# Expert rows of a product-key retrieval handled one by one instead of by pairs

## The chip, the cores and the metric

One core of a Trainium2 chip runs the whole program. The metric is the device time of one execution in microseconds; for the kernel before it is the median of three runs.

## The reference

Two layers of a hybrid diffusion block over 256 context and 256 latent tokens of width 1024, all in float32. Each layer mixes tokens (pooling, gated linear attention, latent attention, a gated merge), then retrieves experts (PEER). The change touches only the retrieval:

```python
t1, i1 = lax.top_k(s1, PEER_TOPK)
t2, i2 = lax.top_k(s2, PEER_TOPK)
...
top, j = lax.top_k(cand, PEER_TOPK)
eid = jnp.take_along_axis(cid, j, axis=-1)
g = jax.nn.softmax(top, axis=-1).astype(xs.dtype)
a = jax.nn.gelu(jnp.einsum('nd,nhjd->nhj', xs, u[eid]), approximate=False)
return jnp.einsum('nhj,nhjd->nd', g * a, v[eid])
```

Each token has 8 heads with 16 experts each. An expert is a row of `u` and a row of `v`, 1024 floats each.

## The kernel before

The work stands in four **passes** of token mixing: pass 0 (layer 0, context), pass 1 (layer 0, latent), pass 2 (layer 1, context, only the keys, values and states that latents read) and pass 3 (layer 1, latent). Passes 0, 1 and 3 end in `queries`, which computes the key scores, and each of these three has a **group** of 256 expert rows; pass 2's output for context is not needed. A group is 2 tiles of 128 tokens, each 8 units (heads) of 16 rows. A **row** J is one expert of one head for the 128 tokens of a tile. There are 768 rows. Group 0's rows stand beside pass 1, group 1's beside pass 2, and group 2's have nothing beside them but the last queries and the final norm.

One row goes through these steps:

- POOL (L1968) gathers `u` and `v` of its 128 experts, 128 x 2048 floats, into slot J % 6 of `ring`. It waits for `row_used`: the row six back must be done.
- DVE (L1494) takes the dot product of 128x1024 with the token, into `dots`. Between the first 8 rows of a unit it also takes the steps of the next unit's top-k (`choose`).
- ACT takes the gelu (L997, for the two rows of a pair at once), the product with the softmax weight (L1000) and a 128x64 diagonal (L1007), for each row.
- PE (L452) multiplies the diagonal with the `v` half of the slot in four 64-row matmuls, added up in banks 6 and 7, and increments `row_used`.

The mixing is matmuls by weight quads of 1 MB (`quad`, `project`, `mm`, all at L438), loaded by SP. A quad is mostly 16 matmuls of 256 columns. Pass 1 uses three slots for quads, since the ring is taken by rows; pass 3 has seven.

Where a row stands between the matmuls of a pass is decided when the program is built. `Plan` keeps a clock: a load or gather takes PER_LOAD of the DMA after those ahead of it and lands LANDS later. `breathe(hole)` is called after each piece of a pass, and emits rows as long as the next row's landing + LAG is within its clock plus half of `hole`, and below `limit`. `emit` (L470) writes the row's matmuls on PE, moves the clock, and asks for the gather six rows on. Linear attention calls `breathe(3.0)` ahead of each of its units (L652); `breathe()` has a hole of 0; beside a pass, `limit` is the end of the group. ACT and DVE follow PE's places: `rows_before` writes a row ahead of the eviction that it was emitted before. All engines work in the order written. What no `breathe` has taken by the end of a pass, `rows_until` writes there.

```python
            self.free = max(self.free, t) + PER_LOAD
            landings.append(self.free + LANDS)
...
                for u in range(len(units) + 1):
                    if u < len(units):
                        breathe(3.0)
                        intra(u)
```

Of the kernel before, what the change touches and what calls it, by code (L numbers as in the profile page):

```python
# [54 lines left out]
GROUP_PAIRS = GROUP_ROWS // 2  # L55
TILE_PAIRS = TILE_ROWS // 2
UNIT_PAIRS = PTOP // 2
# [5 lines left out]
PER_LOAD, LANDS, LAG = 2.5, 2.0, 5.0  # L63
# [6 lines left out]
TURN_FROM, TURN_EVERY, TURN_LAG = 24, 4, 2  # L70
# [83 lines left out]
def build(nc, d, cnt, logs):  # L154
# [6 lines left out]
    with ctx:  # L161
# [167 lines left out]
        def first_pair(g):  # L329
            return g * GROUP_PAIRS  # L330

        def turns_at(m):

            return first_pair(GROUPS - 1) + TURN_FROM + m * TURN_EVERY

        def tile_end(k):

            return (k + 1) * TILE_PAIRS + 4

        def rows_beside(p):  # L340

            return 0 if p.beside is None else first_pair(p.beside + 1)

        def rows_of_queries(g, q):

            return first_pair(g) + (2 * q + 1 if q < 3 else UNITS) * UNIT_PAIRS

        def reached(n, now, deep):

            if n % TILE_PAIRS == 0:  # L350
                deep = 1
            return placed.get(n - deep, (0, 0.0))[0] <= now
# [31 lines left out]
        def _(pe):  # L384
# [55 lines left out]
            def row_pair(n):  # L440
                for J in (2 * n, 2 * n + 1):
                    k, first = J // TILE_ROWS, J % TILE_ROWS == 0
                    if first and J:
                        for g in range(2):
                            pe.wait_ge(*at("evicted", "acc", k - 1, g))

                    pe.wait_ge(S["diag_ready"], J + 1)
                    for h in range(2):
                        out = slice(h * BLK, (h + 1) * BLK)
                        for g in range(2):  # L450
                            mine = slice(g * BLK, (g + 1) * BLK)
                            x = nc.tensor.matmul(acc[g][out, :], diag[mine, J % 4, :],  # L452
                                                 ring[mine, J % RING, D + h * 512:D + (h + 1) * 512],
                                                 start=first, stop=J % TILE_ROWS == TILE_ROWS - 1, skip_group_check=True)
                    x.then_inc(S["row_used"], 1)
# [14 lines left out]
            def emit(n):  # L470
                landing = plan.row(2 * n + 1)
                placed_now[n] = (len(job_log), landing)
                plan.now = max(plan.now, landing + LAG) + 0.2
                row_pair(n)
                if n % TILE_PAIRS == 1 and n // TILE_PAIRS in (1, 2, 3):
                    tile_sum(n // TILE_PAIRS - 1)
                if n == 5 * TILE_PAIRS + 3:
                    token_sums(0)
                for J in (2 * n, 2 * n + 1):
                    plan.now += 0.95  # L480
                    if (J + RING) // GROUP_ROWS == J // GROUP_ROWS:
                        plan.gather()
                cur["next"] = n + 1
# [438 lines left out]
            for p in PASSES:  # L922
# [24 lines left out]
                else:  # L947
                    cur["pace"] = 0.0
                    rows_until(first_pair(p.beside + 1))
# [15 lines left out]
            rows_until(first_pair(GROUPS))  # L965
# [1158 lines left out]
```

## Time and profile before

| what | value |
|---|---|
| median of 3 runs | 3447.25 us (3441.25 to 3448.82) |
| the profiled execution's own time | 3441.62 us |
| its span | 3439.5 us |
| mean granted TensorE clock | 0.895 of full |
| PE, DVE, ACT, POOL busy | 2810.3, 1919.4, 1111.6, 853.5 us |
| DMA | 1071.76 MB, of it 805.36 MB on the queue of the gathers |

Times in rows are microseconds from the start of the span. A slice digit is a busy share in tenths. A matmul of this program has two records in the trace, so a quad's 16 matmuls are x32. PE's ends are modelled.

### The profile page before, as it was taken

Reading aid. Unit: us, or ns where it says so; the run is one execution under the profiler, and the core shown is the slowest. Engines: PE = TensorE matmul, PEld = TensorE weight load, DVE = VectorE, ACT = ScalarE, POOL = GpSimd, SP = SyncE. Lnnn points to the kernel's source line nnn. Section 1 sums busy time; section 2 is a strip of 40 time slices with the busy share of each in tenths; the row PEclk is TensorE's granted clock in tenths of the full one; section 3 lists DMA queues with packets and bytes.
Section 4 is the critical chain, followed back from the end, with each engine's and each line's share of the span. In section 5 each row is a group of like instructions: output and inputs, shape, how many; then the busy total and the mean of one; then the engine's idle time right before and its main releaser. Section 6 shows DMA issues by size and latency. Waiting matters only on the chain.

```text
span 3439.5 us, 40717 instructions
## 1 busy us (share of the span) xinstructions
PE 2810.3 (82%) x15162; PEld 1750.6 (51%) x15162; DVE 1919.4 (56%) x4582; ACT 1111.6 (32%) x3213; POOL 853.5 (25%) x772
## 2 busy tenths in 40 slices
PE   8999998989888999888775555699999986655555
PEld 6777887655545666564431111278788841211111
DVE  4564764566676556456676766422300256666665
ACT  2232002343574455323533232232310123323222
POOL 0000001234332333223344444200000034444443
PEclk9999999999999999999898776899999987776776
DMA  8264764989998999879999999733144299999998
GB/s 327 99 208 148 289 239 169 369 339 373 373 358 329 417 421 420 336 299 371 404 372 420 415 412 412 308 111 110 57 152 151 73 376 414 411 419 403 411 415 335
DMA packets 151780, 1071.76 MB, mean 312 GB/s; under 512 B 16668, under 2 KB 19356, under 8 KB 23200
## 3 DMA queue, kind: packets, MB, share of 16 engines
q0 software_dynamic: 110592, 805.36, 57.8%
q1 hardware_dynamic: 40992, 263.82, 20.5%
q8 instruction: 120, 1.97, 0.2%
q14 instruction: 76, 0.62, 0.0%
HBM read 1068.06 MB, written 1.05 MB: 311 GB/s over the span
## 4 chain that ended last, share of the span: by engine, by line
PE 51%; DMA 26%; DVE 12%; ACT 6%; issue 3%; POOL 2%; SPq 0%; DVEq 0%; POOLq 0%; ACTq 0%
PE bank L438 38%; DMA ring<-in_experts,eid 25%; PE bank L452 11%; DVE ring L1494 5%; POOL ring L1968 2%; ACT topk_work L1007 1%; ACT topk_work L1000 1%; DMA ring<-in_quads 1%; ACT topk_work L997 1%; ACT L997 1%; DVE state L1729 1%; PE bank L465 1%; PE bank L687 0%; DVE topk_work L1464 0%; PE bank L568 0%
## 5 line engine op out<-in xcount | busy, mean ns | idle before, releaser
L1968 POOL DMA_INDIRECT ring<-in_experts,eid x768 | 853.3, 1111 | 2563.2 <-PE bank L452 1284.2
L452 PE MATMUL bank<-ring,topk_work 64*64 64x512 f32 x6144 | 975.0, 763 | 557.6 <-ACT topk_work L1007 544.3
L1494 DVE CUSTOM_DVE_ANT_0 ring<-ring,h2tok 128x1024 f32<-128x1024 f32 x768 | 937.4, 1225 | 589.1 <-DMA ring<-in_experts,eid 574.9
L452 PEld LDWEIGHTS bank<-ring,topk_work 64*64 64x64 f32 x6144 | 234.7, 158 | 1185.5 <-ACT topk_work L1007 878.3
L997 ACT ACTIVATE topk_work<-topk_work 128x2 f32<-128x2 f32 x384 | 78.0, 203 | 1139.9 <-DVE topk_work L1494 1132.6
L438 PE MATMUL bank<-h_even,weights 128*128 128x256 f32 (+1 forms) x1280 | 293.2, 388 | 4.4 <-ACT h_even L1080 4.0
L438 PEld LDWEIGHTS bank<-h_even,weights 128*128 128x128 f32 (+1 forms) x1280 | 240.9, 190 | 60.8 <-issue 22.8
L438 PE MATMUL bank<-h_odd,weights 128*128 128x256 f32 (+1 forms) x1008 | 228.3, 382 | 0.0
L1007 ACT ACTIVATE topk_work<-const,topk_work 128x64 f32<-128x64 f32 x768 | 225.6, 341 | 0.2 <-ACT topk_work L1000 0.2
L438 PEld LDWEIGHTS bank<-h_odd,weights 128*128 128x128 f32 (+1 forms) x1008 | 187.5, 189 | 49.9 <-issue 23.8
L1000 ACT ACTIVATE topk_work<-topk_work 128x1 f32<-128x1 f32 x768 | 184.6, 287 | 12.6
L438 PE MATMUL bank<-h_even,ring 128*128 128x256 f32 x736 | 163.6, 381 | 1.3 <-DVE h_odd L1752 1.1
L438 PEld LDWEIGHTS bank<-h_even,ring 128*128 128x128 f32 x736 | 138.9, 190 | 23.9 <-issue 5.0
L997 ACT ACT_TABLE_LOAD x100 | 128.3, 1283 | 22.3 <-DVE topk_work L1494 20.7
L1392 DVE COPY ab<-bank 128x256 f32<-128x256 f32 x92 | 38.7, 421 | 161.3 <-PE bank L438 161.3
L1054 ACT ACTIVATE ab<-bank 128x256 f32<-128x256 f32 x88 | 32.5, 383 | 266.1 <-PE bank L438 266.1
L438 PE MATMUL bank<-weights,h_even 128*128 128x256 f32 x512 | 114.5, 382 | 0.0
L438 PEld LDWEIGHTS bank<-weights,h_even 128*128 128x128 f32 x512 | 96.6, 191 | 19.7 <-issue 7.1
L1624 DVE SCALAR_TENSOR_TENSOR scores<-ring,scores 128x512 f32<-128x512 f32 x154 | 103.4, 747 | 0.0
L438 PE MATMUL bank<-ab,ring 128*128 128x256 f32 x448 | 99.1, 380 | 1.8 <-DVE ab L1883 1.3
L438 PE MATMUL bank<-ab,weights 128*128 128x256 f32 x416 | 94.7, 382 | 1.3 <-DVE ab L1883 1.3
L438 PEld LDWEIGHTS bank<-ab,ring 128*128 128x128 f32 x448 | 84.9, 190 | 14.0 <-DVE ab L1883 1.6
(252 smaller groups left out, 3243.6 us busy)
## 6 DMA issues: line engine op xcount, KB each, us to landing
weights<-in_quads SPq DMA_DIRECT2D x151, 1024.0 KB
ring<-in_quads SPq DMA_DIRECT2D x84, 1024.0 KB, 4.9
ring<-in_experts,eid POOLq DMA_INDIRECT x768
weights<-in_quads SPq DMA_DIRECT2D x6, 768.0 KB
ring<-in_quads SPq DMA_DIRECT2D x6, 768.0 KB, 4.5
weights<-in_quads SPq DMA_DIRECT2D x12, 256.0 KB
xT<-in_xT SPq DMA_DIRECT2D x2, 1024.0 KB, 11.7
out<-state SPq DMA_DIRECT2D x4, 256.0 KB, 5.3
```

The costliest lines, as they stand in the source:

```text
L438: return nc.tensor.matmul(out, lhsT, rhs, start=first, stop=last, **kw)
L452: x = nc.tensor.matmul(acc[g][out, :], diag[mine, J % 4, :], ring[mine, J % RING, D + h * 512:D + (h + 1) * 512], start=first, stop=J % TI ...
L465: x = nc.tensor.matmul(b[:, c * P + h * BLK:c * P + (h + 1) * BLK], sums(k, h)[:, c * P:(c + 1) * P], ident[:, g * BLK:(g + 1) * BLK], sta ...
L997: nc.scalar.activation(gel[:, m:m + 2], dots[:, par, j:j + 2], ACT.Gelu).then_inc(S["act_gelu"], 1)
L1000: nc.scalar.activation(gelw[:, m + c:m + c + 1], gel[:, m + c:m + c + 1], ACT.Copy, scale=wts[:, par, j + c:j + c + 1]).then_inc(S["act_ge ...
L1007: nc.scalar.activation(diag[:, (J + c) % 4, :], ident_blk, ACT.Copy, scale=gelw[:, m + c:m + c + 1]).then_inc(S["diag_ready"], 1)
L1054: x = nc.scalar.activation(out, b, ACT.Copy, scale=1.0 if scale is None else scale)
L1392: v.tensor_copy(out, b).then_inc(*mark(DVE_EV, ("evicted",) + key))
L1494: v.tensor_tensor_reduce(row, row, h2tok[:, u // UNITS % 2, :], 1.0, 0.0, ALU.mult, ALU.add, dots[:, u % 2, j:j + 1]).then_inc(S["dot_done ...
L1624: x = v.scalar_tensor_tensor(out=part[:, s, :], in0=w[:, kk, :], scalar=cT[:, c, s:s + 1], in1=part[:, s, :], op0=ALU.mult, op1=ALU.add)
L1729: x = v.scalar_tensor_tensor(out=state[:, dd, h, :], in0=state[:, dd, h, :], scalar=decay[:, u % 3, h, cc:cc + 1], in1=b[:, (h % 2) * DV:( ...
L1968: pool.indirect_dma_start(ring[:, J % RING, :], None, d["experts"], bass.IndirectOffsetOnAxis(eid[:, u % 2, j:j + 1], 0)).then_inc(gathere ...
```

## The change

A row is written by itself on PE, ACT and DVE. ACT takes one gelu of 128x1, one product and one diagonal for each row, and waits for one dot product. The planner emits single rows: it looks at the landing of row J instead of the pair's second, moves its clock by 0.1 + 0.95 for a row instead of 0.2 + 2 x 0.95 for a pair, and LAG is 4.0 instead of 5.0. Counts in pairs become counts in rows. Tile sums, turns and the next unit's softmax are placed at the matching rows. `breathe` and its calls keep their holes. The diff, cut to its core:

```diff
-GROUP_PAIRS = GROUP_ROWS // 2
-TILE_PAIRS = TILE_ROWS // 2
-UNIT_PAIRS = PTOP // 2
 RING = 6
 BANKS = 6
 FIXED, EXTRA = 3, 4
 
 
-PER_LOAD, LANDS, LAG = 2.5, 2.0, 5.0
+PER_LOAD, LANDS, LAG = 2.5, 2.0, 4.0
 LEAD_CHOICE = 10.0
 
 
 BESIDE, PACE = 0.1, 1.0
 DIAG_LAG = 3.0
 
-TURN_FROM, TURN_EVERY, TURN_LAG = 24, 4, 2
+TURN_FROM, TURN_EVERY, TURN_LAG = 48, 8, 4
...
-            def row_pair(n):
-                for J in (2 * n, 2 * n + 1):
-                    k, first = J // TILE_ROWS, J % TILE_ROWS == 0
-                    if first and J:
-                        for g in range(2):
-                            pe.wait_ge(*at("evicted", "acc", k - 1, g))
-
-                    pe.wait_ge(S["diag_ready"], J + 1)
-                    for h in range(2):
-                        out = slice(h * BLK, (h + 1) * BLK)
-                        for g in range(2):
-                            mine = slice(g * BLK, (g + 1) * BLK)
-                            x = nc.tensor.matmul(acc[g][out, :], diag[mine, J % 4, :],
-                                                 ring[mine, J % RING, D + h * 512:D + (h + 1) * 512],
-                                                 start=first, stop=J % TILE_ROWS == TILE_ROWS - 1, skip_group_check=True)
-                    x.then_inc(S["row_used"], 1)
+            def row(J):
+
+                k, first = J // TILE_ROWS, J % TILE_ROWS == 0
+                if first and J:
+                    for g in range(2):
+                        pe.wait_ge(*at("evicted", "acc", k - 1, g))
+
+                pe.wait_ge(S["diag_ready"], J + 1)
+                for h in range(2):
+                    out = slice(h * BLK, (h + 1) * BLK)
+                    for g in range(2):
+                        mine = slice(g * BLK, (g + 1) * BLK)
+                        x = nc.tensor.matmul(acc[g][out, :], diag[mine, J % 4, :],
+                                             ring[mine, J % RING, D + h * 512:D + (h + 1) * 512],
+                                             start=first, stop=J % TILE_ROWS == TILE_ROWS - 1, skip_group_check=True)
+                x.then_inc(S["row_used"], 1)
...
-            def emit(n):
-                landing = plan.row(2 * n + 1)
-                placed_now[n] = (len(job_log), landing)
-                plan.now = max(plan.now, landing + LAG) + 0.2
-                row_pair(n)
-                if n % TILE_PAIRS == 1 and n // TILE_PAIRS in (1, 2, 3):
-                    tile_sum(n // TILE_PAIRS - 1)
-                if n == 5 * TILE_PAIRS + 3:
+            def emit(J):
+                landing = plan.row(J)
+                placed_now[J] = (len(job_log), landing)
+                plan.now = max(plan.now, landing + LAG) + 0.1
+                row(J)
+                if J % TILE_ROWS == 3 and J // TILE_ROWS in (1, 2, 3):
+                    tile_sum(J // TILE_ROWS - 1)
+                if J == 5 * TILE_ROWS + 7:
                     token_sums(0)
-                for J in (2 * n, 2 * n + 1):
-                    plan.now += 0.95
-                    if (J + RING) // GROUP_ROWS == J // GROUP_ROWS:
-                        plan.gather()
-                cur["next"] = n + 1
+                plan.now += 0.95
+                if (J + RING) // GROUP_ROWS == J // GROUP_ROWS:
+                    plan.gather()
+                cur["next"] = J + 1
 
             def token_sums(t):
 
@@ -492,7 +488,7 @@
             def breathe(hole=0.0):
 
                 end = plan.now + hole
-                while cur["next"] < cur["limit"] and plan.row(2 * cur["next"] + 1) + LAG <= plan.now + hole / 2:
+                while cur["next"] < cur["limit"] and plan.row(cur["next"]) + LAG <= plan.now + hole / 2:
...
-            def row_pair(n):
-                J = 2 * n
+            def row(J):
                 u, j = divmod(J, PTOP)
                 par = u % 2
-                if n % TILE_PAIRS == 0 and n // TILE_PAIRS in (1, 2, 3):
-                    tile_out(n // TILE_PAIRS - 1)
-                if n == 5 * TILE_PAIRS + 2:
+                if J % TILE_ROWS == 0 and J // TILE_ROWS in (1, 2, 3):
+                    tile_out(J // TILE_ROWS - 1)
+                if J == 5 * TILE_ROWS + 4:
                     last_squares(0)
-                if n == 5 * TILE_PAIRS + 6:
+                if J == 5 * TILE_ROWS + 12:
                     last_root(0)
                 if j == 0:
                     act.wait_ge(S["wts_ready"], u + 1)
-                m = n % 4 * 2
-
-                act.wait_ge(S["dot_done"], J + 2)
-                nc.scalar.activation(gel[:, m:m + 2], dots[:, par, j:j + 2], ACT.Gelu).then_inc(S["act_gelu"], 1)
-                act.wait_ge(S["act_gelu"], 3 * n + 1)
-                for c in range(2):
-                    nc.scalar.activation(gelw[:, m + c:m + c + 1], gel[:, m + c:m + c + 1], ACT.Copy,
-                                         scale=wts[:, par, j + c:j + c + 1]).then_inc(S["act_gelu"], 1)
+                m = J % 8
+
+                act.wait_ge(S["dot_done"], J + 1)
+                nc.scalar.activation(gel[:, m:m + 1], dots[:, par, j:j + 1], ACT.Gelu).then_inc(S["act_gelu"], 1)
+                act.wait_ge(S["act_gelu"], 2 * J + 1)
+                nc.scalar.activation(gelw[:, m:m + 1], gel[:, m:m + 1], ACT.Copy, scale=wts[:, par, j:j + 1]).then_inc(
+                    S["act_gelu"], 1)
                 if J >= 4:
 
-                    act.wait_ge(S["row_used"], J - 2)
-                for c in range(2):
-                    act.wait_ge(S["act_gelu"], 3 * n + 2 + c)
-                    nc.scalar.activation(diag[:, (J + c) % 4, :], ident_blk, ACT.Copy,
-                                         scale=gelw[:, m + c:m + c + 1]).then_inc(S["diag_ready"], 1)
-                if j == 4 and u + 1 < GROUPS * 2 * UNITS and (u + 1) not in LEADS:
+                    act.wait_ge(S["row_used"], J - 3)
+                act.wait_ge(S["act_gelu"], 2 * J + 2)
+                nc.scalar.activation(diag[:, J % 4, :], ident_blk, ACT.Copy, scale=gelw[:, m:m + 1]).then_inc(S["diag_ready"], 1)
+                if j == 5 and u + 1 < GROUPS * 2 * UNITS and (u + 1) not in LEADS:
...
-                    if placed[n][0] > now and not (placed[n][1] + DIAG_LAG <= when and reached(n, now, 2)):
+                    if placed[n][0] > now and not (placed[n][1] + DIAG_LAG <= when and reached(n, now, 4)):
...
-            def row_pair(n):
-                for J in (2 * n, 2 * n + 1):
-                    u, j = divmod(J, PTOP)
-                    if j == 0:
-                        for m in range(2):
-                            if u % UNITS == 0:
-                                dve.wait_ge(*at("evicted", "ht", u // UNITS // 2, u // UNITS % 2, m))
-
-                    dve.wait_ge(gathered[J % RING], 16 * (J // RING + 1))
-                    row = ring[:, J % RING, 0:D]
-                    v.tensor_tensor_reduce(row, row, h2tok[:, u // UNITS % 2, :], 1.0, 0.0, ALU.mult, ALU.add,
-                                           dots[:, u % 2, j:j + 1]).then_inc(S["dot_done"], 1)
-                    if u + 1 < GROUPS * 2 * UNITS and (u + 1) not in LEADS:
-                        if j < PTOP // 2:
-                            choose(u + 1, 2 * j)
-                            choose(u + 1, 2 * j + 1)
-                if n % TILE_PAIRS == 0 and n // TILE_PAIRS in (1, 2, 3):
-                    tile_out(n // TILE_PAIRS - 1)
-                if n % TILE_PAIRS == 3 and n // TILE_PAIRS in (1, 2, 3):
-                    add_tile(n // TILE_PAIRS - 1)
-                if n == 5 * TILE_PAIRS:
+            def row(J):
+                u, j = divmod(J, PTOP)
+                if j == 0:
+                    for m in range(2):
+                        if u % UNITS == 0:
+                            dve.wait_ge(*at("evicted", "ht", u // UNITS // 2, u // UNITS % 2, m))
+
+                dve.wait_ge(gathered[J % RING], 16 * (J // RING + 1))
+                row = ring[:, J % RING, 0:D]
+                v.tensor_tensor_reduce(row, row, h2tok[:, u // UNITS % 2, :], 1.0, 0.0, ALU.mult, ALU.add,
+                                       dots[:, u % 2, j:j + 1]).then_inc(S["dot_done"], 1)
+                if u + 1 < GROUPS * 2 * UNITS and (u + 1) not in LEADS:
+                    if j < PTOP // 2:
+                        choose(u + 1, 2 * j)
+                        choose(u + 1, 2 * j + 1)
+                if J % TILE_ROWS == 1 and J // TILE_ROWS in (1, 2, 3):
+                    tile_out(J // TILE_ROWS - 1)
+                if J % TILE_ROWS == 7 and J // TILE_ROWS in (1, 2, 3):
+                    add_tile(J // TILE_ROWS - 1)
+                if J == 5 * TILE_ROWS + 1:
                     last_sum(0)
-                if n == 5 * TILE_PAIRS + 7:
+                if J == 5 * TILE_ROWS + 15:
                     last_norm(0)
...
-                    deep = 2 if n % TILE_PAIRS == 3 else 3
+                    deep = {1: 2, 7: 4}.get(n % TILE_ROWS, 6)
```

The instructions of TensorE in the program of before, in linear attention of pass 1, from the middle of its first unit's outputs on; L452 is the rows (four matmuls each), L438 and L604 the pass, with `gla_work`, `scratch` and `state` its tiles:

```order
255 L452 MATMUL bank<-ring,topk_work 64x512 x24
256 L438 MATMUL bank<-state,gla_work 64x256 x4
257 L438 MATMUL bank<-scratch 128x128 x4
258 L604 MATMUL bank<-const,scratch 128x128 x4
259 L438 MATMUL bank<-const,dr 128x128 x4
260 L452 MATMUL bank<-ring,topk_work 64x512 x8
261 L438 MATMUL bank<-ab,gla_work 128x256 x4
262 L438 MATMUL bank<-state,gla_work 64x256 x4
263 L438 MATMUL bank<-ab,gla_work 128x256 x8
264 L452 MATMUL bank<-ring,topk_work 64x512 x24
265 L438 MATMUL bank<-state,gla_work 64x256 x4
266 L438 MATMUL bank<-h_odd,weights 128x256 x16
```

The same place in the change, where rows are L449, the pass is L435 and L600, and L462 is a tile's sum:

```order
266 L449 MATMUL bank<-ring,topk_work 64x512 x24
267 L435 MATMUL bank<-state,gla_work 64x256 x4
268 L449 MATMUL bank<-ring,topk_work 64x512 x332
269 L462 MATMUL bank<-const,h2tok 128x64 x16
270 L449 MATMUL bank<-ring,topk_work 64x512 x496
271 L435 MATMUL bank<-scratch 128x128 x4
272 L600 MATMUL bank<-const,scratch 128x128 x4
273 L435 MATMUL bank<-const,dr 128x128 x4
274 L435 MATMUL bank<-ab,gla_work 128x256 x4
275 L435 MATMUL bank<-state,gla_work 64x256 x4
```

Right behind the first unit's last state outputs, the rows up to the end of the group (332 + 496 matmuls, 207 rows) now stand ahead of the third unit; before, 2 to 6 rows stood at each place. From there to the key scores of pass 1's `queries` the change has no L449.

TensorE in pass 2 before, from the last quad of values on to the start of the first unit (L604):

```order
588 L452 MATMUL bank<-ring,topk_work 64x512 x8
589 L438 MATMUL bank<-weights,h_even 128x256 x8
590 L452 MATMUL bank<-ring,topk_work 64x512 x16
591 L438 MATMUL bank<-const,dr 128x128 x4
592 L604 MATMUL bank<-const,gla_work 128x128 x4
593 L452 MATMUL bank<-ring,topk_work 64x512 x8
594 L604 MATMUL bank<-const,gla_work 128x128 x4
595 L438 MATMUL bank<-const,dr 128x128 x4
596 L452 MATMUL bank<-ring,topk_work 64x512 x8
597 L438 MATMUL bank<-ab,gla_work 128x256 x8
```

The same place in the change:

```order
474 L449 MATMUL bank<-ring,topk_work 64x512 x12
475 L435 MATMUL bank<-weights,h_even 128x256 x8
476 L449 MATMUL bank<-ring,topk_work 64x512 x12
477 L435 MATMUL bank<-const,dr 128x128 x4
478 L449 MATMUL bank<-ring,topk_work 64x512 x284
479 L462 MATMUL bank<-const,h2tok 128x64 x16
480 L449 MATMUL bank<-ring,topk_work 64x512 x496
481 L600 MATMUL bank<-const,gla_work 128x128 x8
482 L435 MATMUL bank<-const,dr 128x128 x4
483 L435 MATMUL bank<-ab,gla_work 128x256 x8
```

Here the rows up to the end of group 1 (284 + 496 matmuls, 195 rows) stand ahead of the rest of the pass, which is 115 matmuls without a row among them, 91 of 256 columns and 24 of 128; before, it had rows between most of its pieces, and its last 150 rows behind it. On ACT, the program has 149 table loads, where it had 232.

## Rows read from the trace of the kernel before

**Rows 1.** The page: span, and its 40 slices of 86 us.

```profile
span 3439.5 us, 40717 instructions
...
PE   8999998989888999888775555699999986655555
...
PEclk9999999999999999999898776899999987776776
DMA  8264764989998999879999999733144299999998
GB/s 327 99 208 148 289 239 169 369 339 373 373 358 329 417 421 420 336 299 371 404 372 420 415 412 412 308 111 110 57 152 151 73 376 414 411 419 403 411 415 335
```

**Rows 2.** Busy by stage: stretch, length, busy of each engine, clock, DMA share, GB/s.

```profile
572.00:758.00 186.00, 168.73 (x944) 110.51 (x942) 99.04 (x246) 69.30 (x202) 56.98 (x51) 0.95 0.91 358
758.00:1495.00 737.00, 673.64 (x3760) 432.26 (x3759) 447.16 (x1122) 344.64 (x855) 233.06 (x211) 0.97 0.92 369
...
2305.00:2756.00 451.00, 439.64 (x2040) 372.62 (x2041) 99.44 (x249) 81.43 (x197) 4.69 (x5) 0.99 0.31 108
```

**Rows 3.** Rows alone: all instructions first, then (PE, PEld, DVE, POOL) those on `ring`.

```profile
1830.00:2211.00 381.00, 217.35 (x1232) 52.55 (x1224) 248.47 (x602) 110.86 (x404) 159.16 (x144) 0.75 0.99 405
...
1830.00:2211.00 381.00, 213.71 (x1200) 48.90 (x1192) 181.22 (x148) 0.00 (x0) 159.16 (x144) 0.75 0.99 405
2810.00:3100.00 290.00, 164.27 (x928) 38.27 (x920) 140.27 (x115) 0.00 (x0) 125.97 (x116) 0.76 1.01 413
3100.00:3430.00 330.00, 195.20 (x1024) 44.02 (x1024) 155.16 (x127) 0.00 (x0) 136.07 (x123) 0.70 0.98 400
```

**Rows 4.** TensorE in time: start, length, what; pass 1, then pass 3.

```profile
756.31 1.94 PE L438 MATMUL bank<-state,gla_work 128*64 128x256 f32 x8
758.26 1.13 PE L438 MATMUL bank<-scratch 128*128 128x128 f32 x8
...
1494.76 3.62 PE L438 MATMUL bank<-h_odd,weights 128*128 128x256 f32 x16
1500.89 3.60 PE L452 MATMUL bank<-ring,topk_work 64*64 64x512 f32 x16 [2.51 <-ACT topk_work L1007]
...
2305.30 1.13 PE L438 MATMUL bank<-scratch 128*128 128x128 f32 x8 [0.56 <-DVE h_odd L1752]
...
2756.47 7.07 PE L438 MATMUL bank<-h_even,weights 128*128 128x256 f32 x32
```

**Rows 5.** Line L438 alone in pass 1's stretch and pass 3's.

```profile
758.00:1495.00 737.00, 452.27 (x1952) 357.61 (x1951) 0.97 0.92 369
2305.00:2756.00 451.00, 429.39 (x1944) 361.47 (x1945) 0.99 0.31 108
```

**Rows 6.** TensorE in time: pass 2's place, and where its stage ends.

```profile
1687.95 0.60 PE L604 MATMUL bank<-const,gla_work 128*128 128x128 f32 x4
1692.99 3.69 PE L452 MATMUL bank<-ring,topk_work 64*64 64x512 f32 x16 [4.45 <-ACT topk_work L1007]
...
2211.61 3.79 PE L465 MATMUL bank<-const,h2tok 128*128 128x64 f32 x32 [0.79 <-DVE h2tok L1392]
2215.37 4.89 PE L438 MATMUL bank<-scratch,const 128*128 128x256 f32 x16
```

**Rows 7.** The page's groups of ScalarE for a row: busy, mean ns | idle before.

```profile
L997 ACT ACTIVATE topk_work<-topk_work 128x2 f32<-128x2 f32 x384 | 78.0, 203 | 1139.9 <-DVE topk_work L1494 1132.6
...
L1007 ACT ACTIVATE topk_work<-const,topk_work 128x64 f32<-128x64 f32 x768 | 225.6, 341 | 0.2 <-ACT topk_work L1000 0.2
...
L1000 ACT ACTIVATE topk_work<-topk_work 128x1 f32<-128x1 f32 x768 | 184.6, 287 | 12.6
...
L997 ACT ACT_TABLE_LOAD x100 | 128.3, 1283 | 22.3 <-DVE topk_work L1494 20.7
```

**Rows 8.** Waits in the tail, 2810 to 3430 us: in all, times, longest.

```profile
POOL ring L1968 <- PE bank L452: 325.4, 177, 5.8
```

**Rows 9.** The page's DMA issues: size, median us to landing.

```profile
ring<-in_quads SPq DMA_DIRECT2D x84, 1024.0 KB, 4.9
```

More of the change, by code:

```diff
@@ L327, in gate_work, with first_row @@
             return scr[:, m, :] if m < 3 else E[:, 0:512]
-        def first_pair(g):
-            return g * GROUP_PAIRS
+        def first_row(g):
+            return g * GROUP_ROWS
         def turns_at(m):
-            return first_pair(GROUPS - 1) + TURN_FROM + m * TURN_EVERY
+            return first_row(GROUPS - 1) + TURN_FROM + m * TURN_EVERY
         def tile_end(k):
-            return (k + 1) * TILE_PAIRS + 4
+            return (k + 1) * TILE_ROWS + 8
         def rows_beside(p):
-            return 0 if p.beside is None else first_pair(p.beside + 1)
+            return 0 if p.beside is None else first_row(p.beside + 1)
         def rows_of_queries(g, q):
-            return first_pair(g) + (2 * q + 1 if q < 3 else UNITS) * UNIT_PAIRS
+            return first_row(g) + (2 * q + 1 if q < 3 else UNITS) * PTOP
         def reached(n, now, deep):
-            if n % TILE_PAIRS == 0:
+            if n % TILE_ROWS == 0:
                 deep = 1
@@ L948, in _ @@
                     cur["pace"] = 0.0
-                    rows_until(first_pair(p.beside + 1))
+                    rows_until(first_row(p.beside + 1))
                     tile_sum(2 * p.beside + 1)
@@ L964, in _ @@
                 full(x, "turned", m)
-            rows_until(first_pair(GROUPS))
+            rows_until(first_row(GROUPS))
             token_sums(1)
@@ L1037, in rows_until @@
                     cur["next"] += 1
-                    row_pair(cur["next"] - 1)
+                    row(cur["next"] - 1)
             def rows_before(*key):
@@ L1363, in _ @@
                 else:
-                    rows_until(first_pair(p.beside + 1))
+                    rows_until(first_row(p.beside + 1))
                     tile_out(2 * p.beside + 1)
@@ L1376, in _ @@
                     copy_out(x_tok[:, m, :] if m < 4 else vec_tok[:, m - 4, :], b[:, :], "turned", m)
-            rows_until(first_pair(GROUPS))
+            rows_until(first_row(GROUPS))
             last_squares(1)
@@ L1553, in rows_until @@
                     cur["next"] += 1
-                    row_pair(cur["next"] - 1)
+                    row(cur["next"] - 1)
             def rows_before(*key):
@@ L1942, in _ @@
                 else:
-                    rows_until(first_pair(p.beside + 1))
+                    rows_until(first_row(p.beside + 1))
                     tile_out(2 * p.beside + 1)
@@ L1949, in _ @@
                 copy_out(x_tok[:, m, :] if m < 4 else vec_tok[:, m - 4, :], b[:, :], "turned", m)
-            rows_until(first_pair(GROUPS))
+            rows_until(first_row(GROUPS))
             last_sum(1)
```

## The prediction

> **What bounds the kernel now.** I read the page's slices first, then the busy time by stage, then the waits, last the chain of work on TensorE around the places where the change moves rows.
>
> The slices [rows 1] show three kinds of time: PE at 9 tenths with little DMA (the start, and slices 27 to 32), PE and DMA both near 9 (slices 8 to 20), and DMA at 9 with PE at 5 or 6 and a lower granted clock (slices 21 to 25, and the last eight). The table by stage [rows 2] says the same in numbers. From 758 to 1495 us pass 1 runs with expert rows beside it: PE busy 674 of 737 us, DMA share 0.92. From 2305 to 2756 us pass 3 runs the same program with no rows: 451 us, PE busy 440, DMA share 0.31. Where rows are alone the DMA share is 0.98 to 1.01 at 400 to 413 GB/s [rows 3]. There the vector engine did 148, 115 and 127 dot products in 381, 290 and 330 us, so one row costs (381 + 290 + 330) / 390 = 2.57 us. A row gathers 128 x 2048 floats, 1.049 MB, and 1.049 MB at 405 GB/s is 2.59 us: rows alone are bound by their gathers. PE needs only 217 us of 381 there, and DVE 248 [rows 3].
>
> So the kernel is short because rows and projections overlap: the rows need the DMA, the projections need PE. PE takes its instructions in the order written, so how the rows stand between the projections decides the time.
>
> **The change, part by part.**
>
> *1. Where rows stand in pass 1.* This is the large term. The planner in `breathe` emits a row while its landing + LAG is within half the hole of its clock. After emitting, its clock stands 0.1 + 0.95 = 1.05 us behind landing + LAG, and the next row lands PER_LOAD = 2.5 us later. The next one is therefore taken when 2.5 - 1.05 = 1.45 us fits in half the hole, and `breathe(3.0)` gives 1.5. It never stops before the limit. For a pair, the step was 5.0 us against 0.2 + 1.9, a gap of 2.9 us, and it stopped. The order rows show the result: at the `breathe(3.0)` ahead of linear attention's third unit, 332 + 496 matmuls, rows 49 to 255, stand in one block (207 rows, with only the tile sum between), and then all the rest of pass 1 has no row beside it.
>
> The time before: that place is at 758.26 us (the third unit's first matmuls, behind the state outputs of 756.31), with 46 rows done, and the last key scores ahead of group 1's rows end at 1494.76 [rows 4]. That is 736.5 us for 210 rows and the projections (the wait at 1500.89 is behind it). After: the block is 207 x 2.57 = 532 us. The projections alone are read from pass 3, from the same matmuls at 2305.30 to 2756.47: 451.2 us [rows 4]. That it is the same work, line L438 shows: 1952 records in the one window, 1944 in the other [rows 5]. Three more rows (46 to 48) now stand ahead of the place, in a stretch whose DMA share is 0.91 [rows 2]: 3 x 2.57 = 8 us. Term: 8 + 532 + 451 - 736.5 = **+254 us**.
>
> *2. Where rows stand in pass 2.* The same rule fires again. At 1687.95 us before [rows 6], rows up to 313 are done; in the change rows up to 316 are, and then 284 + 496 matmuls, rows 317 to 511 (195 rows), stand in one block. The rest of pass 2, 115 matmuls, comes after it. Before, that place to the tile sum at 2211.61 took 523.7 us [rows 6]. After: 3 rows more, 8 us, then 195 x 2.57 = 501, then the rest. Of its 115 matmuls 91 have 256 columns: at 7.07 us for 32 records (two a matmul) [rows 4] that is 40 us; the 24 of 128 columns, at 1.13 us for 8 records [rows 4], 7 us. A state update that PE waits for may add some; pass 3 loses little there, and I take 55, with bounds of 46 (nothing waits) and 90 (a wait like the 4.45 us one at 1692.99 ahead of each of ten steps). Term: 8 + 501 + 55 - 523.7 = **+40 us**.
>
> *3. The row itself.* The pair's gelu on 128x2 takes 203 ns, once for two rows [rows 7]; now there are 768 of 128x1. The count of products (287 ns) and diagonals (341 ns) is unchanged. The addition is 384 x 0.2 = 77 us of ACT, at most 384 x 0.287 = 110 by the nearest 128x1 row. ACT then needs about 0.83 us of the 2.57 us per row, and it waits for dots 1132.6 us in all [rows 7], so this lies beside the gathers and costs nothing; without that cover it would be those 77 us. The table loads written into the program fall from 232 to 149, because rows no longer alternate with other functions. 83 x 1.283 us = 106 us of ACT go, but they were in the mixed part of pass 1, whose new form is already priced at pass 3's 451 us. Not counted again.
>
> *4. The slot.* A single row frees its ring slot without waiting for its partner, about 2.5 us sooner for the first of two. POOL waits 325 us for PE's releases in the tail [rows 8], so gathers can be asked for sooner. But the DMA share is already about 1. The best slice moved 421 GB/s [rows 1], which is 2.49 us a row, so the gain is between 0 and 0.08 us over about 652 rows that stand alone (207 + 195 + some 250 of the last group): 0 to 52 us. The three stretches are nearer to full than to starved, and I take 0.03 us, **-20 us**. Nothing excludes a loss as the finer requests interleave; 0.03 us the other way is my bound, +20.
>
> A rule of the Trainium skill, "DMA: Bandwidth & Descriptors", section "Where 436 GB/s comes from", has the HBM side bind such a load near 358 GB/s. By it a row would take 2.93 us and the two blocks 402 x 0.36 = 145 us more. The trace disagrees with it here: 405 and 413 GB/s over hundreds of us [rows 3]. The sum goes by the rows.
>
> *5. The smaller edits* (LAG 4, the places of tile sums, turns, softmax_exp at row 5) move work by a row or two: 0, hidden under the gathers; rows of the first and last group start one projection sooner, about the 2.51 us wait of the first pair [rows 4] more or less, 3 us either way.
>
> **Sum:** 254 + 40 - 20 = **+274 us** against this execution's own 3441.6 us (its span is 3439.5 [rows 1]): 3716. The median of the runs shown is 3447.25, 5.6 above it, so 3722.
>
> **The rivals.**
>
> A. *Ring-bound, not DMA-bound (faster than before).* If the gathers waited for slots and not for the DMA, singles would lift the row rate in all 652 rows. For: POOL waits on PE [rows 8]. Against: DMA share 0.98 to 1.01 [rows 3]. It decides from (254 + 40) / 652 = 0.45 us less a row, that is below 2.12 us. With the ring out of the way the next bound is DVE, 248 / 148 = 1.68 us a row [rows 3]: 652 x 0.89 = -580, about 3155 us. Chance 1%.
>
> B. *The rows-alone rate improves to the best slice or a little beyond.* 2.49 us: -52 instead of -20, and a mixed stage that gains as much again: about 3660. For: the tail between gathers has bubbles (400 against 413 GB/s). The same page, section "Bandwidth", puts the fabric at 435 GB/s; by that, a row would be 2.41 us and the time 3637. Chance 9%.
>
> C. *Pass 1's projections alone are slower than pass 3's.* Pass 1 keeps three weight slots where pass 3 has seven. For: a weight load behind a released slot is exposed if it takes over two quads' time. Against: a quad's 16 matmuls take 7.07 us [rows 4], and loads of 1024 KB land in 4.9 us at the median [rows 9], well within two. If each of some 64 quads waited 1 us: +64, about 3790. PE also leaves the block at a low clock, as at 2215.37, where 16 records took 4.89 us [rows 6], against 3.62 at 1494.76 [rows 4]. Chance 9%.
>
> D. *The blocks cost nothing*, since the mixed stage is DMA-bound at 0.92 anyway. It would need the projections' 451 us to hide; PE's order forbids it. Within 0.2% of before: 1%.
>
> My forecast has the remaining 80%, 3680 to 3770 by its own bounds (20 us for the row rate, 9 to 35 for pass 2, some 10 for the joints).
>
> **How the numbers follow.** Likeliest 3722; the range 3675 to 3790 takes in C and most of the forecast's bounds. One measurement tells 0.2% (7 us) from no change; faster by more than that is A, 0.01; within it D, 0.01; slower 0.98.
>
> **What would show it.** In the changed profile: PE idle tenths (4 to 6) and DMA at 9 from about 765 to 1300 us, then some 450 us with PE at 9, DMA near 3 and no gather; a second such stretch to about 2450, with pass 2's end behind it for 50 to 60 us; then pass 3 unchanged in length and a tail of about 670 us. ACT table loads 149. Wrong if: rows alone come at under 2.4 us (A, B), or the stretch after the first block is over 480 us (C), or gathers continue beside the projections (D).

## The result, and the profile after

The change takes 3695.8 us (median of 4 runs, 3692.9 to 3702.3) against 3448.0 (4 runs, 3441.3 to 3450.9): the ratio is 1.072, with an interval of 1.070 to 1.075. It is slower by 248 us, where 274 were forecast, and inside the range. The profiled execution took 3702.3 us, at a span of 3700.3, which is 260.8 more than the span of before.

The page of the change, its 40 slices (92.5 us each), and its groups of ScalarE for a row:

```profile
span 3700.3 us, 41399 instructions
...
PE   8989999876666799998886666689999997666666
...
PEclk9999999976766699999996666689999997766666
DMA  8346738899999822444999999933314349999998
GB/s 316 109 164 228 284 119 344 342 380 419 415 421 418 371 91 69 151 156 179 378 397 421 419 421 419 421 154 114 104 67 149 124 188 390 421 421 409 421 419 351
...
L992 ACT ACTIVATE topk_work<-topk_work 128x1 f32<-128x1 f32 x768 | 155.1, 202 | 1001.7 <-DVE topk_work L1485 1000.7
...
L994 ACT ACTIVATE topk_work<-topk_work 128x1 f32<-128x1 f32 x768 | 226.2, 295 | 24.9
```

Set this beside [rows 1]. The band where PE and DMA were both near 9, slices 8 to 20 there, is mostly gone. In its place stand slices 9 to 14 (DMA 8 or 9, PE 6 or 7, clock 6 or 7) and slices 15 to 19 (PE 8 or 9, DMA 2 to 4). The page shows the same work done one half after the other.

Busy time of the change by stage (length, PE, PEld, DVE, ACT, POOL, granted clock, DMA share, GB/s): the first block, the rest of pass 1, the second block, the rest of pass 2, the end.

```profile
769.00:1290.00 521.00, 348.33 (x1690) 61.35 (x1688) 354.34 (x867) 210.07 (x670) 210.66 (x203) 0.68 1.00 414
1290.00:1745.00 455.00, 439.16 (x2040) 372.41 (x2036) 101.09 (x257) 85.94 (x205) 6.32 (x6) 0.99 0.34 120
...
1937.00:2429.00 492.00, 329.87 (x1612) 59.94 (x1608) 330.85 (x807) 202.11 (x644) 202.57 (x192) 0.68 1.00 415
2429.00:2481.00 52.00, 45.95 (x222) 36.89 (x214) 21.59 (x47) 14.91 (x42) 0.00 (x0) 0.94 0.13 43
...
3360.00:3690.00 330.00, 221.56 (x1046) 37.23 (x1050) 220.17 (x528) 134.48 (x426) 136.24 (x126) 0.67 0.99 409
```

The second line is the twin of pass 3's in [rows 2]: 2040 records, PE 439 us, and six gathers. The same view for instructions on `ring` counts the rows (the x before 0.00 is DVE's):

```profile
769.00:1290.00 521.00, 344.34 (x1656) 57.70 (x1656) 253.65 (x207) 0.00 (x0) 210.66 (x203) 0.68 1.00 414
1937.00:2429.00 492.00, 325.14 (x1572) 55.33 (x1568) 238.91 (x195) 0.00 (x0) 202.57 (x192) 0.68 1.00 415
```

207 rows in 521 us and 195 in 492: 2.52 us a row in both.

TensorE in time at the joints, the lines that answer to [rows 4, 6]:

```profile
767.40 1.94 PE L435 MATMUL bank<-state,gla_work 128*64 128x256 f32 x8
773.84 3.19 PE L449 MATMUL bank<-ring,topk_work 64*64 64x512 f32 x12 [4.49 <-ACT topk_work L1000]
...
1289.05 1.09 PE L449 MATMUL bank<-ring,topk_work 64*64 64x512 f32 x8 [0.47 <-ACT topk_work L1000]
1290.07 1.16 PE L435 MATMUL bank<-scratch 128*128 128x128 f32 x8
...
1738.83 1.12 PE L435 MATMUL bank<-weights,ab 128*128 128x128 f32 x8
1745.95 3.57 PE L449 MATMUL bank<-ring,topk_work 64*64 64x512 f32 x16 [6.00 <-DVE h2tok L1384]
...
1938.54 1.16 PE L435 MATMUL bank<-const,dr 128*128 128x128 f32 x8
1944.67 5.40 PE L449 MATMUL bank<-ring,topk_work 64*64 64x512 f32 x24 [4.98 <-ACT topk_work L1000]
...
2430.45 1.79 PE L600 MATMUL bank<-const,gla_work 128*128 128x128 f32 x8
...
2481.69 3.76 PE L462 MATMUL bank<-const,h2tok 128*128 128x64 f32 x32 [1.01 <-DVE h2tok L1384]
```

Read as differences, with the end of one piece as the start of the next:

| piece | forecast, us | measured, us |
|---|---|---|
| rows 46 to 48 ahead of the first block | +8 | 769.3 - 758.3 = +11.0 |
| first block, 207 rows | 532 | 1290.1 - 769.3 = 520.7 |
| rest of pass 1 | 451 | 1741.0 - 1290.1 = 450.9 |
| less pass 1 mixed, before | -736.5 | -736.5 |
| next stage, three rows more | +8 | (1939.5 - 1741.0) - 193.2 = +5.3 |
| second block, 195 rows | 501 | 2430.5 - 1939.5 = 491.0 |
| rest of pass 2 | 55 | 2481.7 - 2430.5 = 51.2 |
| less that stage before | -523.7 | -523.7 |
| from the last tile sum to the end | 0 | (3700.3 - 2481.7) - (3439.5 - 2211.6) = -9.3 |
| gain of the row rate, booked apart | -20 | in the blocks and the end |
| sum | +274 | +260.6 |

(1741.0 is the end of the first half of the key scores at 1738.83, 1.12 us, plus 1.0 for the second half, which stands behind two rows.)

### The profile page after: what moved, and what is told of

Same layout as the page of the kernel before. It is cut to its first block, busy times and chain, and to the rows that moved or that the text cites. A ratio compares the mean times of both kernels' runs of the same rounds, so it can differ in the third digit from the quotient of the medians.

```text
span 3700.3 us, 41399 instructions
## 1 busy us (share of the span) xinstructions
PE 3021.9 (82%) x15162; PEld 1728.3 (47%) x15162; DVE 1931.9 (52%) x4582; ACT 1202.2 (32%) x3514; POOL 822.1 (22%) x772
## 4 chain that ended last, share of the span: by engine, by line
PE 51%; DMA 31%; DVE 9%; ACT 7%; issue 2%; POOL 0%; SPq 0%; ACTq 0%; DVEq 0%; POOLq 0%
PE bank L435 41%; DMA ring<-in_experts,eid 30%; PE bank L449 8%; DVE ring L1485 4%; ACT topk_work L1000 1%; ACT topk_work L994 1%; DMA ring<-in_quads 1%; ACT L992 1%; ACT topk_work L992 1%; DVE state L1720 0%; PE bank L683 0%; ACT L1020 0%; POOL ring L1959 0%; PE bank L564 0%; ACT gla_work L1142 0%
## 5 line engine op out<-in xcount | busy, mean ns | idle before, releaser
L449 PE MATMUL bank<-ring,topk_work 64*64 64x512 f32 x6144 | 1200.1, 877 | 598.7 <-ACT topk_work L1000 576.2
L1959 POOL DMA_INDIRECT ring<-in_experts,eid x768 | 821.9, 1070 | 2855.6 <-DVE ab L1384 1632.3
L449 PEld LDWEIGHTS bank<-ring,topk_work 64*64 64x64 f32 x6144 | 209.5, 170 | 1535.3 <-ACT topk_work L1000 1451.2
L992 ACT ACTIVATE topk_work<-topk_work 128x1 f32<-128x1 f32 x768 | 155.1, 202 | 1001.7 <-DVE topk_work L1485 1000.7
L435 PE MATMUL bank<-h_even,weights 128*128 128x256 f32 (+1 forms) x1280 | 292.5, 387 | 4.4 <-ACT h_even L1072 3.5
L1000 ACT ACTIVATE topk_work<-const,topk_work 128x64 f32<-128x64 f32 x768 | 267.6, 348 | 73.6 <-ACT topk_work L994 3.0
L435 PEld LDWEIGHTS bank<-h_even,weights 128*128 128x128 f32 (+1 forms) x1280 | 240.4, 190 | 59.0 <-issue 21.9
L994 ACT ACTIVATE topk_work<-topk_work 128x1 f32<-128x1 f32 x768 | 226.2, 295 | 24.9
L435 PE MATMUL bank<-h_odd,weights 128*128 128x256 f32 (+1 forms) x1008 | 229.8, 386 | 0.2 <-DVE h_even L1743 0.2
L435 PEld LDWEIGHTS bank<-h_odd,weights 128*128 128x128 f32 (+1 forms) x1008 | 191.8, 192 | 41.1 <-issue 13.7
L435 PE MATMUL bank<-h_even,ring 128*128 128x256 f32 x736 | 163.4, 381 | 2.5 <-DMA ring<-in_quads 1.3
L435 PEld LDWEIGHTS bank<-h_even,ring 128*128 128x128 f32 x736 | 138.8, 190 | 25.5 <-issue 5.3
L1871 DVE TENSOR_TENSOR gla_work<-vv_ctx,bank 128x256 f32<-128x256 f32 x32 | 13.5, 421 | 196.5 <-PE bank L435 196.5
L435 PE MATMUL bank<-weights,h_even 128*128 128x256 f32 x512 | 115.1, 382 | 0.0
L1298 ACT ACTIVATE vv_ctx<-bank 128x256 f32<-128x256 f32 x48 | 18.4, 384 | 296.5 <-PE bank L435 296.5
L435 PEld LDWEIGHTS bank<-weights,h_even 128*128 128x128 f32 x512 | 96.8, 191 | 19.4 <-issue 5.9
L435 PE MATMUL bank<-ab,ring 128*128 128x256 f32 x448 | 99.1, 380 | 1.8 <-DVE ab L1874 1.3
L435 PE MATMUL bank<-ab,weights 128*128 128x256 f32 x416 | 91.8, 379 | 1.3 <-DVE ab L1874 1.3
```

Source lines behind the costliest of these rows:

```text
L435: return nc.tensor.matmul(out, lhsT, rhs, start=first, stop=last, **kw)
L449: x = nc.tensor.matmul(acc[g][out, :], diag[mine, J % 4, :], ring[mine, J % RING, D + h * 512:D + (h + 1) * 512], start=first, stop=J % TI ...
L992: nc.scalar.activation(gel[:, m:m + 1], dots[:, par, j:j + 1], ACT.Gelu).then_inc(S["act_gelu"], 1)
L994: nc.scalar.activation(gelw[:, m:m + 1], gel[:, m:m + 1], ACT.Copy, scale=wts[:, par, j:j + 1]).then_inc(S["act_gelu"], 1)
L1000: nc.scalar.activation(diag[:, J % 4, :], ident_blk, ACT.Copy, scale=gelw[:, m:m + 1]).then_inc(S["diag_ready"], 1)
L1298: nc.scalar.activation(gate_buf(n)[:, m % 8, :], b[:, 0:TS], ACT.Sigmoid).then_inc(*mark(ACT_EV, ("evicted", "gz%d" % br, n, c)))
```

## The experiments

The runs were taken in three groups, each beside its own runs of before. The median of before was 3443.3 us in the first group (no block, blocks with pairs, half gathers, single rows in the pair kernel's places), 3437.0 in the second (one block only; no block with LAG 5.0 or 6.0) and 3439.8 in the third (the rest). Between groups the ratios to before are the safer measure.

**Is it the placement or the single row?** One number undoes the block: half of 2.8 is 1.4, under the 1.45 us that the planner needs to take the next single row.

```diff
-                        breathe(3.0)
+                        breathe(2.8)
```

> The change with one number altered: breathe(2.8) instead of breathe(3.0) in linear attention, so that half the hole (1.4 us) is under the 1.45 us gap between two single rows. The order then has no block of 207 or 195 rows; rows 49 to 369 stand between the projections again. Theory (the placement is the whole loss, single rows themselves gain a little): 3410 to 3450 us, about 3430, since the +235 and +18 us of the two blocks go and the last group's 9 us gain stays. Rival (single rows cost by themselves, by their extra gelu and finer waits on PE, ACT or POOL, and the block only hides it): 3500 us or more.

Measured: 3482.8 us (4 runs), ratio 1.0116 [1.0096, 1.0137]. The two blocks go and with them 213 of the 248 us (209 by the ratios). But the theory's range was missed by 33 us: single rows between the projections cost something the theory had not.

The converse, pairs with a block:

```diff
+                        if (n, u) in ((1, 2), (2, 0)):
+                            rows_until(cur["limit"])
                         breathe(3.0)
```

> The kernel before, pairs untouched, with all rows up to the group's end forced into one block at the two places where the change has them (ahead of pass 1's third unit and pass 2's first): 210 and 198 rows. Theory (placement): about the time of the change, somewhat slower by the pair's row rate of 2.57 instead of 2.52 us: 3700 to 3735 us. Rival (single rows cost by themselves): well under the change, 3600 us or less.

Measured: 3728.1 us, ratio 1.083 [1.081, 1.085]. Pairs do not save a kernel whose rows stand in blocks. In its time on TensorE, the first block ends and the rest of pass 1 begins at 1292.77:

```profile
1290.89 1.95 PE L452 MATMUL bank<-ring,topk_work 64*64 64x512 f32 x16 [1.42 <-ACT topk_work L1009]
1292.77 1.16 PE L438 MATMUL bank<-scratch 128*128 128x128 f32 x8
```

The same trace has the first block's 210 rows from 754.2 to 1292.8 and the second's 198 from 1939.7 to 2450.0: 2.56 and 2.58 us a row, where the change's blocks took 2.52 in both. The rest of pass 1 took 449.6 us, from 1292.8 to 1742.4.

**Which block?** `breathe(2.8)` in one pass only.

```diff
-                        breathe(3.0)
+                        breathe(2.8 if n == 1 else 3.0)
```

> The change with breathe(2.8) in pass 1 only, so that pass 1 has no block and pass 2 has its block of 195 rows. Against the run with no block at all (3483 us), theory (pass 2's block costs the 51 us of the pass that then stands behind it, less what rows alone gain in rate: +18 us against the pair kernel): 3490 to 3520 us. Rival (the block of pass 2 is the dear one, or both weigh alike): over 3550 us.

Measured: 3499.9 us, 17 above the run without a block. In its trace the key scores of pass 1 end at 1543, against 1495 before and 1741 in the change.

```diff
-                        breathe(3.0)
+                        breathe(2.8 if n == 2 else 3.0)
```

> The change with breathe(2.8) in pass 2 only: pass 1 keeps its block of 207 rows, pass 2 has none. Theory: the change's 3696 us less 10 to 30: 3660 to 3690 us. Rival (both weigh alike): under 3620 us.

Measured: 3682.3 us, 199 or 200 above it. 17 + 199.5 = 216.5, and both blocks together cost 3695.8 - 3482.8 = 213: the blocks add up within the runs' noise, and pass 1's is by far the dearer. By the ratios to before (1.0170 and 1.0704 against 1.0116) the two are 19 and 202 us. Both theories' ranges held.

**Are rows alone bound by the bytes of their gathers?** Each gather brings 1024 floats per partition instead of 2048. The kernel leaves out the other half: the table is read as half rows, of which the expert's number picks one, and the product with `v` uses what the slot held before.

```diff
-                pool.indirect_dma_start(ring[:, J % RING, :], None, d["experts"],
+                pool.indirect_dma_start(ring[:, J % RING, 0:D], None, d["experts"].rearrange("n (a c) -> (n a) c", a=2),
```

> The change, but each gather brings 1024 floats per partition instead of 2048 (half a row of the table, only into the half that the dot product reads; the product by v uses what lies in the slot from before). Theory (rows that stand alone are bound by the bytes of their gathers, 2.52 us a row): the two blocks shorten to the next bound, at 1.7 to 2.0 us a row (DVE needs about 1.6, PE 1.98 at its lower clock), so 3260 to 3400 us. Rival (the ring's turn of waits and the latency of a gather bound the rows): the blocks stay near 2.5 us a row and the time falls by under 50 us, above 3650 us.

Measured: 3333.5 us (one run). Instructions on `ring`, in the second part of the first block, of this kernel and then of the change:

```profile
934.00:1171.00 237.00, 161.19 (x992) 32.56 (x984) 146.13 (x121) 0.00 (x0) 149.75 (x118) 0.83 0.79 264
```

```profile
983.00:1290.00 307.00, 205.14 (x992) 34.28 (x984) 149.14 (x122) 0.00 (x0) 119.91 (x118) 0.67 0.99 412
```

1.96 us a row against 2.52, at a DMA share of 0.79 against 0.99. With all bytes the gathers bind; with half they no longer fill the DMA, and what binds then was not tested. Six slots and every other step of a row let rows pass at 1.96 us. Half the bytes also shorten a gather's own stay in its slot, so this run alone does not part the ring from the DMA; together with the share of 0.99 to 1.00 in the blocks it speaks against rival A, whose rate of under 2.12 us a row the change never showed.

**The single row by itself.** The planner looks at the second row's landing and emits two at once, so that PE's order is the pair kernel's. ACT and DVE still handle single rows.

```diff
-PER_LOAD, LANDS, LAG = 2.5, 2.0, 4.0
+PER_LOAD, LANDS, LAG = 2.5, 2.0, 5.0
...
-                while cur["next"] < cur["limit"] and plan.row(cur["next"]) + LAG <= plan.now + hole / 2:
+                while cur["next"] < cur["limit"] and plan.row(cur["next"] + 1) + LAG <= plan.now + hole / 2:
                     emit(cur["next"])
+                    emit(cur["next"])
```

> The change with single rows on ACT and DVE, but the planner looks at the second row's landing, emits two rows at once and has LAG 5.0, so that PE's order is that of the kernel before. Theory (a single row's own gain is the earlier free slot, 0.03 to 0.06 us a row where rows stand alone, 406 rows here): 3415 to 3445 us. Rival (the extra 384 gelus and waits cost on the path): 3455 us or more, up to 77 us more.

Measured: 3427.4 us, ratio 0.9952 [0.9935, 0.9969]: half a per cent faster than before, and faster than the change. In the trace the order on PE is that of before but for one row's place or two. From here one line makes ACT wait for the partner again:

```diff
-                act.wait_ge(S["dot_done"], J + 1)
+                act.wait_ge(S["dot_done"], (J | 1) + 1)
```

> The run with single rows in the pair kernel's places (3427 us, 16 under before), but ACT waits for the dot products of both rows of a pair before the first one's gelu; gelus, products and diagonals stay single. Theory (the 16 us come from the first row's slot that is freed without its partner): the gain goes, 3438 to 3460 us, as before or worse by the extra gelus. Rival (it comes from something else, such as the finer waits on row_used): it stays, 3420 to 3432 us.

Measured: 3469.1 us, ratio 1.0080 [1.0056, 1.0104], 9 us beyond the theory's range. The gain goes and more. By the ratios, single rows that wait for their partners stand 28 us over the pair kernel, and single rows that don't stand 17 under it. The early start is worth some 44 us, and more than half of it pays for what single rows cost otherwise. Where rows stand alone, 590 us of the last group show it: instructions on `ring`, in the run that does not wait for the partner and then in the one that does.

```profile
2820.00:3410.00 590.00, 370.69 (x1876) 63.15 (x1873) 286.50 (x234) 0.00 (x0) 249.19 (x233) 0.71 1.01 418
```

```profile
2850.00:3440.00 590.00, 337.36 (x1836) 72.41 (x1828) 280.34 (x229) 0.00 (x0) 260.34 (x229) 0.73 1.00 408
```

234 rows against 229, 2.52 us a row against 2.58. The last tile sum ahead of pass 3 shows where the rest lies: it stands at 2211.61 before [rows 6], and in these two, at

```profile
2205.05 3.25 PE L462 MATMUL bank<-const,h2tok 128*128 128x64 f32 x14 [0.81 <-DVE h2tok L1385]
```

```profile
2232.46 3.79 PE L462 MATMUL bank<-const,h2tok 128*128 128x64 f32 x32 [0.79 <-DVE h2tok L1385]
```

So 21 us of the loss, and 7 of the gain, lie ahead of 2211, mostly where rows stand beside the passes; from there on the three take 1228, 1223 and 1230 us.

**Why is the version without blocks slower than before?** My first idea was LAG 4.0: rows stand too early for their diagonals, and attention waits behind them.

```diff
-PER_LOAD, LANDS, LAG = 2.5, 2.0, 4.0
+PER_LOAD, LANDS, LAG = 2.5, 2.0, 5.0
...
-                        breathe(3.0)
+                        breathe(2.8)
```

> Single rows with breathe(2.8) and LAG 5.0: each row stands 1 to 3 rows later between the projections than with LAG 4.0. The run with LAG 4.0 took 3483 us, 40 above before, most of it in latent attention of pass 1 (169 us for a stretch that took 133). Theory (rows that stand too early make PE wait for their diagonal, and scores and softmax behind them wait in turn): 3420 to 3450 us. Rival (it is the single places themselves, one row after each small piece, that break attention's chain): 3465 to 3490 us.

Measured: 3446.1 us, ratio 1.0017 [0.9999, 1.0035]. With LAG 6.0 in its place:

```diff
-PER_LOAD, LANDS, LAG = 2.5, 2.0, 5.0
+PER_LOAD, LANDS, LAG = 2.5, 2.0, 6.0
```

> The same with LAG 6.0, rows one or two later still. Theory (too early): no better than LAG 5.0 by more than 10 us, since then the waits are gone and a free slot waits longer: 3415 to 3455 us. Rival (single places themselves): 3465 to 3490 us, as with LAG 5.0.

Measured: 3445.8 us, ratio 1.0019 [1.0001, 1.0037]. LAG 4.0 costs 37 us where rows stand singly (34 by the ratios), and later than 5.0 brings nothing. Next the single rows in the pair kernel's places (3427.4 us) with LAG 4.0:

```diff
-PER_LOAD, LANDS, LAG = 2.5, 2.0, 5.0
+PER_LOAD, LANDS, LAG = 2.5, 2.0, 4.0
```

> Single rows emitted two at once in the pair kernel's manner, but LAG 4.0. Theory (LAG 4.0 alone puts rows too early for their diagonals and costs in latent attention, whether rows stand in ones or twos): 3445 to 3480 us against 3427 with LAG 5.0. Rival (LAG 4.0 hurts only where rows stand singly): 3420 to 3435 us.

Measured: 3430.0 us, 0.9972 [0.9953, 0.9990], 3 us over LAG 5.0. The rival's range held, the theory's did not. The same edit in the kernel before, with its pairs:

```diff
-PER_LOAD, LANDS, LAG = 2.5, 2.0, 5.0
+PER_LOAD, LANDS, LAG = 2.5, 2.0, 4.0
```

> The kernel before, pairs untouched, with LAG 4.0 alone. Theory (LAG 4.0 alone costs): 3460 to 3490 us. Rival (LAG 4.0 does nothing to pairs): 3435 to 3452 us.

Measured: 3467.1 us, 1.0076 [1.0049, 1.0102]: the pair kernel loses 27 us by LAG 4.0 alone. So what the last rival said is wrong too: LAG 4.0 hurts pairs, which do not stand singly. Nor do these two runs share an order on PE. In latent attention, the pairs with LAG 4.0 mostly stand one pair at each place, while the single rows, emitted two at once with LAG 4.0, come as four at every second place. That stretch then took 120 us (962.0 to 1081.8), 17 more than with LAG 5.0, and the rest of the kernel gave most of it back. The pair of runs therefore does not tell what LAG 4.0 costs at fixed places. And in the search for a better version, single rows in the pair kernel's places with LAG 6.0:

```diff
-PER_LOAD, LANDS, LAG = 2.5, 2.0, 5.0
+PER_LOAD, LANDS, LAG = 2.5, 2.0, 6.0
```

> The same with LAG 6.0: a search for a better version. Theory: within 10 us of LAG 5.0, 3417 to 3437 us. Rival (later is better, since PE still waits for diagonals): under 3415 us.

Measured: 3429.6 us, 0.9962 [0.9945, 0.9980], no better than LAG 5.0.

My idea explains most of the time lost, but not where it is lost. These are waits of the run with breathe(2.8) and LAG 4.0, from 934 to 1103 us (in all, times, longest; L683, and L687 before, are the transposes of attention's probabilities):

```profile
PE bank L449 <- ACT topk_work L1000: 24.4, 9, 5.4
ACT gla_work L1046 <- PE bank L683: 20.7, 4, 6.3
```

and of the kernel before in the stretch of the same work, 926 to 1059 us:

```profile
PE bank L452 <- ACT topk_work L1007: 15.6, 9, 3.3
...
ACT gla_work L1054 <- PE bank L687: 5.6, 1, 5.6
```

PE waits longer for ACT's diagonals, and ACT for PE's transposed probabilities. That the two orders hold each other up would fit these lines; they do not prove it. From the first scores with latent keys to attention's last product, the traces have 107 us before (964.8 to 1071.8), 137 with single places and LAG 4.0 (992.6 to 1129.8), still 130 with LAG 5.0 (969.5 to 1099.6) and 127 with LAG 6.0 (971.5 to 1098.0), 103 with singles placed in twos, and 109 for pairs with LAG 4.0. LAG 5.0 gave back 7 us there and some 30 elsewhere. What is left in attention, 23 us over before at LAG 5.0 and 19 at LAG 6.0, goes with the single places; the fours of the run above, at 120 us, show that other places can cost there too.

## Why the prediction was right

1. *Rows in pass 1* (+254 forecast; 11.0 + 520.7 + 450.9 - 736.5 = +246 measured). Shown from both sides: undoing this block alone gives back 3695.8 - 3499.9 = 196 us, and both blocks forced on pairs cost 3728.1 - 3443.3 = 285, where terms 1 and 2 together said 254 + 40 = 294. Pass 3 as the measure of the projections alone came within 2 us twice: 450.9 in the change and 449.6 with pairs, against 451.2. Undoing the block gives back 196 and not 246 because, without it, pass 1 ends at 1543 and not at 1495: single places and LAG 4.0 cost 48 us instead (point 6, and the open question at the end). The block was too long by 11 us, from the row rate of point 4.

2. *Rows in pass 2* (+40; 5.3 + 491.0 + 51.2 - 523.7 = +24). The rest of the pass took 51 us, near the lower bound of 46: in it PE waited 0.8 and 0.6 us for DVE, 1.1 for ACT and 3.2 with no releaser in the trace, and lost nothing more. The feared wait ahead of each of ten steps did not come. Of the 16 us between term and measure, 4 are the rest of the pass, 3 the joint, and 10 the row rate.

3. *The row itself* (nothing). In the change this was right in effect: the blocks kept to the gathers' rate, 2.52 us a row at a DMA share of 1.00. The gelus added 155.1 - 78.0 = 77 us, as forecast. Missed was that the two products of a pair overlapped: mean 287 ns for 184.6 us busy [rows 7], and singly 295 ns for 226.2 us; the diagonals the same, 225.6 to 267.6. So ACT's cost is 161 us, not 77. Where no block covers it, singles that wait for their partners are 28 us slower than pairs; that ACT's time is the cause was only argued. The forecast "costs nothing" holds for the change alone.

4. *The slot* (-20). This term was mis-sized. Rows alone went from 2.57 to 2.52 us, 0.05 instead of 0.03, or 21 us in the blocks and 9 behind them: 30 us. The pairs forced into blocks took 2.56 and 2.58 us at the same places. That its cause is the partner's wait, the run that puts that wait back shows: 2.58 us a row again. The bound from the best slice held: the slices now read 421 GB/s, 2.49 us a row, in seven places, and rival B's 2.49 over whole blocks was not reached.

5. *The rule of the Trainium skill*, "DMA: Bandwidth & Descriptors", section "Where 436 GB/s comes from", that the HBM side binds near 358 GB/s, would have put the time at some 3867 us, an estimate from that figure (3722 + 145). The trace does not agree: the measured 414 and 415 GB/s over both blocks decide against it here.

6. *The smaller edits* (3 us either way). Here the prediction missed a step: LAG 4.0 is not small. It costs 27 us in the pair kernel and 37 with single places, though in sum only 3 where single rows are emitted two at once. In the change most of it does not show, presumably since the blocks leave few rows between projections. It did not touch the forecast, as the forecast compared the change's own order with before.

Rival C got half its condition (three slots) and none of its price: 450.9 us against 451.2. Rival D is refuted by the order itself, and by the six gathers in the 455 us behind the first block. Of the 26 us between forecast and median, 13 are the sum's error (274 against 261), and 13 are the executions: the profile of before lay 6.4 us under its median and the one of the change 6.5 above.

Open is why single places cost 23 us in attention, with some 31 rows in that stretch as before. That each engine then switches between rows and softmax more often would explain it; but fours at every second place cost 17 us in the same stretch, and no run separated the switching from where exactly the rows stand.

## What to carry to other kernels

When a planner decides at build time what stands between what, read the order it made before reading the diff: a gap of 1.45 us against a half hole of 1.5 moved 402 rows and cost 213 us, while every change to the instructions themselves was worth under 50. To price work that no longer overlaps, look for a stage of the same kernel where one half runs alone; here that came within 2 us of 451. And when granularity is changed, retune the placement apart from the handling: single rows in the pair's places are the fastest version here, 3427 to 3430 us with LAG 4.0, 5.0 or 6.0, which the noise does not part.

## What the runs showed of the hardware

- A gather of 1.049 MB every 2.52 us (414 GB/s on average, 421 in the best slices, DMA share 1.00) was held over 521 us. Half the bytes bring 1.96 us a row at a share of 0.79.
- In the blocks PE's granted clock was 0.68 on average, against 0.97 in the same rows mixed with projections [rows 2]; a single row's matmuls then took 1.98 us at places instead of 1.09, and it cost nothing, as the gathers took longer.
- ACT's busy time for 768 products rose from 184.6 to 226.2 us mostly because each now stands alone and no longer overlaps another; their mean rose only from 287 to 295 ns.
